# One row spread by TensorE, and one copy of cosine and sine, in place of a wide packed table and a broadcast mask

## What was changed

The mask, the four norm weight rows and the four lambda rows now come as one 4 KB row on one partition, first on ScalarE's DMA queue. TensorE multiplies a row of ones by its two halves into the two banks `TURNS`, ahead of the first key pass, and VectorE copies the banks to `mask` and `spread_row` ahead of the first tile. Cosine and sine come once each (32 values for each token) in a load of 128 KB; GpSimd turns the sign of one part of the weights and broadcasts over the two halves as it multiplies.

```diff
-CS_AT, QKW_AT, LAM_AT = 0, 2 * ST * DK, 2 * ST * DK + 4 * DK
-PACK_B = LAM_AT + 4 * DK
+ROPE = DK // 2
+PACK_B = 2 * ST * ROPE
+MASK_AT, QKW_AT, LAM_AT = 0, SEQ, SEQ + 4 * DK
+ROW_LEN = LAM_AT + 4 * DK
...
-    staged = at("staged", res, [P, PACK_B])
+    row_in = at("row_in", res, [1, ROW_LEN])
+    spread_row = at("spread_row", res + 4 * K, [P, ROW_LEN - SEQ])
+    angles = at("angles", res + 6 * K, [P, 2, ST, ROPE])
+    ones_row = at("ones_row", res + 7 * K, [1, P])
...
@@ sync
                 if ORDER[u] == "T2":
-                    sp.dma_start(staged[:, :], pack_b).then_inc(s_staged, 16)
-                    sp.dma_start(mask[:, :], mask_row[0, :].partition_broadcast(P)).then_inc(s_staged, 16)
+                    sp.dma_start(angles[:, :, :, :].rearrange("p n t e -> p (n t e)"), pack_b).then_inc(s_angles, 16)
                 load(u)
@@ gpsimd
-            pool.wait_ge(s_staged, 16 * 2)
-            cs = staged[:, CS_AT:QKW_AT].rearrange("p (n t e) -> p n t e", n=2, t=ST)
-            qk_w = staged[:, QKW_AT:LAM_AT].rearrange("p (n w e) -> p n w e", n=2, w=2)
+            qk_w = spread_row[:, 0:4 * DK].rearrange("p (w n h e) -> p w n h e", w=2, n=2, h=2)
+            pool.wait_ge(s_const, 2)
+            pool.tensor_scalar(qk_w[:, :, 1, 0, :], qk_w[:, :, 1, 0, :], -1.0, None, ALU.mult).then_inc(s_tables, 1)
+            pool.wait_ge(s_angles, 16)
+            pool.wait_ge(s_tables, 1)
             for n in range(2):
-                weight = qk_w[:, 1, n, :].unsqueeze(1).to_broadcast([P, ST, DK])
-                pool.tensor_tensor(rope_k[:, n, :, :], cs[:, n, :, :], weight, ALU.mult).then_inc(s_tables, 1)
-            pool.tensor_tensor(rope_q[:, :, :], cs[:, :, 0, :], qk_w[:, 0, :, :], ALU.mult).then_inc(s_tables, 1)
+                angle = angles[:, n, :, :].unsqueeze(2).to_broadcast([P, ST, 2, ROPE])
+                weight = qk_w[:, 1, n, :, :].unsqueeze(1).to_broadcast([P, ST, 2, ROPE])
+                dst = rope_k[:, n, :, :].rearrange("p t (h e) -> p t h e", h=2)
+                pool.tensor_tensor(dst, angle, weight, ALU.mult).then_inc(s_tables, 1)
+            angle = angles[:, :, 0, :].unsqueeze(2).to_broadcast([P, 2, 2, ROPE])
+            dst = rope_q[:, :, :].rearrange("p n (h e) -> p n h e", h=2)
+            pool.tensor_tensor(dst, angle, qk_w[:, 0, :, :, :], ALU.mult).then_inc(s_tables, 1)
@@ scalar
+            act.dma_start(row_in[:, :], row).then_inc(s_row, 16)
             act.dma_start(cols[:, :], pack_a).then_inc(s_cols, 16)
@@ vector
+            dve.memset(ones_row[:, :], 1.0).then_inc(s_onerow, 1)
...
+            dve.wait_ge(s_bcast, 2)
+            dve.tensor_copy(mask[:, :], bank[:, TURNS[0], :]).then_inc(s_const, 1)
+            dve.tensor_copy(spread_row[:, :], bank[:, TURNS[1], :]).then_inc(s_const, 1)
             dve.wait_ge(s_cols, 16)
@@ tensor
+            pe.wait_ge(s_row, 16)
+            pe.wait_ge(s_onerow, 1)
+            for n in range(2):
+                pe.matmul(bank[:, TURNS[n], :], ones_row[:, :], row_in[:, n * SEQ:(n + 1) * SEQ], start=True,
+                          stop=True).then_inc(s_bcast, 1)
+
             key_pass(0)
```

More of the change, by code:

```diff
@@ L214, in rope_tables @@
     cos, sin = np.cos(angle), np.sin(angle)
-    both = np.stack([np.concatenate([cos, cos], 1), np.concatenate([-sin, sin], 1)]).astype(np.float32)
-    return np.ascontiguousarray(both.reshape(2, ST, P, DK).transpose(2, 0, 1, 3))
+    both = np.stack([cos, sin]).astype(np.float32)
+    return np.ascontiguousarray(both.reshape(2, ST, P, ROPE).transpose(2, 0, 1, 3))
 def key_mask(order, core):
@@ L227, in halo_keep, with build @@
     return keep
-def build(nc, x_turned, x_rows, w_v, w_in, w_out, w_gate, w_up, w_down, pack_a, pack_b, mask_row, out):
+def build(nc, x_turned, x_rows, w_v, w_in, w_out, w_gate, w_up, w_down, pack_a, pack_b, row, out):
     K = 1024
@@ L350, in build @@
     s_cols = sem("columns_loaded")
-    s_staged = sem("staged_loaded")
+    s_angles = sem("rope_angles_loaded")
+    s_row = sem("row_loaded")
+    s_onerow = sem("ones_row_made")
+    s_bcast = sem("row_spread")
+    s_const = sem("spread_row_taken_out")
     s_raw = [sem(f"w_raw_loaded{n}") for n in range(len(PLACES))]
@@ L491, in load @@
                 if PLACES[n][0] == "res" and TURN[u] == 1:
-                    sp.wait_ge(s_tables, 3)
+                    sp.wait_ge(s_tables, 4)
                     sp.wait_ge(s_lam, 2)
@@ L846, in _ @@
                 if k == 8:
-                    lam_in = staged[:, LAM_AT:PACK_B].rearrange("p (n e) -> p n e", n=4)
-                    dve.wait_ge(s_staged, 32)
+                    lam_in = spread_row[:, LAM_AT - SEQ:ROW_LEN - SEQ].rearrange("p (n e) -> p n e", n=4)
+                    dve.wait_ge(s_const, 2)
                     dve.tensor_tensor(lam_in[:, 0:4:2, :], lam_in[:, 0:4:2, :], lam_in[:, 1:4:2, :], ALU.mult).then_inc(s_lam, 1)
@@ L983, in _ @@
             dve.tensor_copy(halo[:, :, HALO:2 * HALO], own[:, :, OWN:OWN + HALO]).then_inc(s_halo, 1)
-            dve.wait_ge(s_tables, 3)
+            dve.wait_ge(s_tables, 4)
             for n in range(ST):
@@ L1557 @@
                                  halo_keep(core), np.zeros((P, PACK_A - KEEP_AT - 1), np.float32)], axis=1)
-        pack_b = np.concatenate([rope_tables(order).reshape(P, 2 * ST * DK), np.tile(qk[None], (P, 1)),
-                                 np.tile(lam[None], (P, 1))], axis=1)
+        row = np.concatenate([key_mask(order, core), qk, lam])[None, :]
         maps.append({"x_turned": in_halves(turned), "x_rows": in_halves(by_rows), **shared, "pack_a": np.ascontiguousarray(pack_a),
-                     "pack_b": np.ascontiguousarray(pack_b), "mask_row": key_mask(order, core)[None, :]})
+                     "pack_b": rope_tables(order).reshape(P, PACK_B), "row": np.ascontiguousarray(row, dtype=np.float32)})
     nc = bass.Bass("TRN2", target_bir_lowering=False, dynamic_dma_scratch_size=1024)
```

## The program it belongs to

```python
q = rope(rms_norm(q, q_norm_w[l]), cos, sin)
k = rope(rms_norm(k, k_norm_w[l]), cos, sin)
lam = exp(sum(lambda_q1 * lambda_k1)) - exp(sum(lambda_q2 * lambda_k2)) + lam_init
sc = where(mask, (q @ k) * scale, -1e30)
p = softmax(sc);  a = p[:, :, 0] - lam * p[:, :, 1]
# rope: t1, t2 = halves of t;  out = concat([t1*c - t2*s, t2*c + t1*s])
```

## Baseline

| | before |
|---|---|
| median of 3 runs | 673.0 us (671.11 to 674.05) |
| profiled execution | 674.7 us, span 673.2 us on its slowest core |
| spans of the 8 cores | 665.2 to 673.2 us |
| granted TensorE clock | 0.987 to 0.997 |
| TensorE matmul busy | 537.2 us (80%) |
| VectorE, ScalarE, GpSimd busy | 155.7, 130.4, 21.0 us |
| DMA | 215.77 MB, 321 GB/s mean, SyncE's queue 96.5% of 16 engines' span |
| `staged` | 512 KB, 15.2 us from issue to landing |
| `mask` | 256 KB, 18.5 us from issue to landing |
| `cols` | 64 KB on ScalarE's queue, 6.3 us from issue to landing |

### One profiled run, no edit

One profiled execution on the slowest core, in us unless ns is written; L12 is line 12 of the kernel. 1 busy time (PEld: TensorE's weight loads), 2 busy tenths in 40 slices (PEclk: granted clock), 3 DMA queues, 4 the chain that ended last, 5 costly groups with the idle time before them and its releaser, 6 DMA issues.

```text
span 673.2 us, 7471 instructions; the slowest of 8 cores (665.2 to 673.2 us)
## 1 busy us (share of the span) xinstructions
PE 537.2 (80%) x2606; PEld 245.4 (36%) x2606; DVE 155.7 (23%) x268; ACT 130.4 (19%) x231; POOL 21.0 (3%) x31
## 2 busy tenths in 40 slices
PE   3999999999999999799998675766666656656665
PEld 2875677532247668233332221212212111111111
DVE  3787655744122110321111001001001000000000
ACT  5682343222123121322111001011011000000000
POOL 0100100200102000000000000000000000000000
PEclk9999999999999999799999999899999999999998
DMA  7999987999999999999999999999999999999995
GB/s 231 302 332 314 341 280 236 272 338 338 318 341 342 315 341 355 314 345 339 314 342 326 324 342 332 335 340 325 337 344 327 336 340 327 333 332 326 335 329 180
DMA packets 56900, 215.77 MB, mean 321 GB/s; under 512 B 3488, under 2 KB 3616, under 8 KB 56864
## 3 DMA queue, kind: packets, MB, share of 16 engines
q1 hardware_dynamic: 56720, 215.23, 96.5%
q10 hardware_dynamic: 144, 0.07, 0.1%
HBM read 214.76 MB, written 0.52 MB: 320 GB/s over the span
## 4 chain that ended last, share of the span: by engine, by line
PE 47%; DMA 38%; SPq 10%; DVE 2%; issue 2%; ACT 1%; DVEq 0%; ACTq 0%
DMA w_raw<-in_w_down 22%; PE bank L1343 19%; PE bank L1165 12%; SPq L517 10%; DMA w_raw<-in_w_gate 9%; DMA w_raw<-in_w_up 6%; PE bank L1420 2%; PE bank L1370 2%; PE bank L1435 2%; PE bank L1421 2%; PE bank L1422 2%; DMA w_raw<-in_w_in 1%; PE bank L1248 1%; PE bank L1309 1%; PE bank L1357 0%
## 5 line engine op out<-in xcount | busy, mean ns | idle before, releaser
L1343 PE MATMUL bank<-w_raw,fn 128*64 128x512 f32 x704 | 166.6, 608 | 58.1 <-DMA w_raw<-in_w_up 32.0
L1343 PE MATMUL bank<-w_raw,hid 128*64 128x512 f32 x344 | 84.3, 607 | 52.9 <-DMA w_raw<-in_w_down 52.9
L1343 PEld LDWEIGHTS bank<-w_raw,fn 128*64 128x64 f32 x704 | 51.6, 138 | 164.6 <-issue 164.3
L642 ACT ACTIVATE bottom<-bank 64x512 f32<-64x512 f32 x37 | 22.0, 594 | 321.7 <-PE bank L1343 289.5
L1343 PEld LDWEIGHTS bank<-w_raw,hid 128*64 128x64 f32 x344 | 25.0, 136 | 110.6 <-issue 110.6
L1165 PE MATMUL bank<-wh,xh 128*128 128x512 f32 x128 | 51.1, 407 | 12.5 <-ACT wh L609 11.3
L1343 PE MATMUL bank<-w_raw,own 128*64 128x512 f32 x256 | 60.4, 602 | 0.0
L1165 PE MATMUL bank<-w_lo,xh 128*128 128x512 f32 x128 | 49.7, 397 | 0.0
L1165 PE MATMUL bank<-wh,w_lo 128*128 128x512 f32 x128 | 49.5, 395 | 0.0
L879 DVE TENSOR_TENSOR u_nat<-bank,bottom 64x512 f32<-64x512 f32 x11 | 7.5, 683 | 107.9 <-ACT bottom L642 107.9
L1343 PE MATMUL bank<-w_raw,mix 128*64 128x512 f32 x128 | 31.1, 630 | 1.1 <-DVE mix L1119 1.1
(11 more groups left out here) (155 smaller groups left out, 389.8 us busy)
## 6 DMA issues: line engine op xcount, KB each, us to landing
w_raw<-in_w_gate SPq DMA_DIRECT2D x44, 1024.0 KB, 22.4
w_raw<-in_w_up SPq DMA_DIRECT2D x44, 1024.0 KB, 22.1
w_raw<-in_w_down SPq DMA_DIRECT2D x43, 1024.0 KB, 12.7
w_raw<-in_w_in SPq DMA_DIRECT2D x39, 1024.0 KB, 18.4
w_raw<-in_w_out SPq DMA_DIRECT2D x16, 1024.0 KB, 22.6
w_raw<-in_w_v SPq DMA_DIRECT2D x8, 1024.0 KB, 21.9
w_raw<-in_x_rows SPq DMA_DIRECT2D x4, 1024.0 KB, 22.2
w_raw<-in_x_turned SPq DMA_DIRECT2D x3, 1024.0 KB, 20.6
```

Of the source, the lines that this page charges most:

```text
L642: act.activation(bottom[:, n % 2, :], bank[OWN:P, BANK[b], :], ACT.Copy).then_inc(s_bottom, 1)
L1343: ins = pe.matmul(bank[rows, BANK[b], :], operand[:, skip + k, 0:OWN], w[:, kk * NB:(kk + 1) * NB], start=k < 2 and (first if k == 0 else ...
```

## Expected

Until about 135 us TensorE was taken to bound the kernel, behind it the weight stream. With the loads' saving nearly all absorbed, 673.0 - 0.45 - 0.5 gave 672.0 us, range 669.0 to 674.3 us.

## On the chip

About level: a run takes 0.45% more time than it did.

| | before | after |
|---|---|---|
| median of 11 runs | 672.8 us (671.10 to 711.86) | 676.6 us (672.16 to 679.16) |
| ratio of the compared runs | | 1.0045, 95% interval 1.0026 to 1.0064 |
| profiled execution, slowest core's span | 674.7 us, 673.2 us | 676.86 us, 675.3 us |
| TensorE matmul busy | 537.2 us | 561.1 us |
| DMA | 215.77 MB | 215.12 MB |

The change makes the kernel 0.45% slower, about 3 us. Executions in which a die fell well behind (701.1 and 711.9 us before, none after) are left out of every ratio and, unless "all executions" is said, of every count and mean here.

What follows compares the result with a forecast made beforehand.

Steps and rivals of the forecast that it cites:

- the sum itself: Whole kernel: 673.0 us less 0.45 us and 0.5 us of TensorE time gives 672.0 us.
- late arrival of the row: Start: single-partition row lands near 11 us, pushing the TensorE-bound stretch about 4 us, to 677 us; slower by over 0.5%: 0.09.
- The loads' saving is absorbed: From 84 to 135 us: units up to 3.7 us earlier turn nearly all into longer buffer waits, the queue already idling 9.4 us.
- The broadcast makes the dip near 20 us: From 15 to 27 us: the 256 KB broadcast perhaps causes the DMA rate's dip to 109-184 GB/s; removing it gives another 1.7 us.
- 0.45 us from an earlier stream: From 34 to 50 us: TensorE's idle 0.45 us, VectorE awaiting ScalarE's rounded tile, goes as the stream comes earlier.
- 0.5 us from a TensorE that has already run: First key products: four took 2.04 us; with two matmuls already run on TensorE, an estimated 0.5 us is gained.
- The spreading fits ahead of the first tile: Start: two spread matmuls and two copies, about 0.7 us each, fit ahead of 11.26 us if the row lands with the columns.
- The columns' delay is absorbed by ScalarE: Start: the row is queued ahead of the columns; ScalarE's idle time behind its first tile absorbs that delay.

Runs made afterwards that it cites:

- run 120: Not a run label but a matmul count: from 236 to 253 us core 2's TensorE ran 120 matmuls in the kernel before, 94 in the changed kernel.

## Looking back

### Why the prediction was wrong

It forecast 672.0 us, 669.0 to 674.3 us, and no change beyond 0.5% as the likely case. The ratio of 1.0045 puts the kernel at about 675.8 us, above the range, though within 0.5%.

**The main cause: TensorE's granted clock.** With the change pairs of neighbouring cores fall more often to a clock of 0.81, for some 160 us at a time, and the core that ends last is mostly one of them (in 8 of 11 executions, and in 7 of 12 of the second set of runs). In the profiled execution core 2 fell at about 230 us, when TensorE is still the limit, ran 94 matmuls from 236 to 253 us where it had run 120, freed buffers later, so that the queue's rate from 253 to 300 us was 306 in place of 327 GB/s, and took 675.3 us where it had taken 671.2 us. At 215 us it had been 0.7 us late, at the start of the next stage 10.5 us. Of the eleven executions with the change the six in which the mean clock of one pair was near 0.905, as with two such stretches, took 677.2 us on average, the other five 674.2 us, and the only one without a low pair 672.5 us, beside 672.8 us for the kernel before. How often the kernel before fell in that comparison isn't known beyond one execution.

In a second set of runs 12 of 48 pairs were low with the change and 1 of 80 without (7 of 92 over all executions). The executions with a low pair took 681.6 us and the three without 679.25 us, where the kernel before took 679.5 us. So the slowest core is as early as in the old kernel when no pair falls, as far as three executions can say, and the low clock is enough for the ratio of 1.0023. On a chip on which nearly all pairs of either kernel were low, 9 of 20 were low twice with the change and 3 of 24 without, and the ratio of 1.0018 (0.9990 to 1.0047) shows no sure difference.

That low pairs come more often with the change is measured on two chips; by what path the change brings it isn't. With the saving of loads alone, the mask and weights being constants, no pair of 48 was low. With the row and the matmuls alone added to the old kernel the ratio was 1.0004, and 10 of 24 pairs were low beside 14 of 40 of the old kernel. With the two copies kept and the matmuls left out the ratio was 1.0035 (1.0011 to 1.0059), with constants for operands again, so the matmuls are not shown to be the cause.

The Trainium skill, page "TensorE: Matmul & The Clock Gate", section "Seeing it yourself", describes a peak-current limiter that takes a whole die to 13/16 of the clock when several of its cores run dense matmuls. The level agrees, 13/16 being the 0.81 of these rows. The extent doesn't: cores 2 and 3 were at 0.81 from 230 to 270 us while cores 0 and 1 of the same die were at 1.00. The measurement decides: here it takes a pair.

**The step that failed** is the sum itself, 673.0 - 0.45 - 0.5 us, with late arrival of the row as its only way to a slower kernel. It took the clock as given and put it at nothing without a reason: the rows that it rested on showed 1.00 up to 135 us, and nothing was asked about the stretch from 230 us on, where TensorE is still full and the clock can take time away. A term for it, about 1 to 2 us for a pair that falls once (for the longer core of a pair 679.4 beside 677.3 us in the second set of runs, or 671.9 beside 670.6 us in the first comparison) and about 5 us for one that falls twice (675.6 beside 670.6 us there), was missing, and so was a rival with that price.

**The loads' saving is absorbed: right in its outcome.** It said that units landing up to 3.7 us earlier would turn into a longer wait for buffers. With the saving alone the kernel took 1.0001 (0.9987 to 1.0016) of the old time, and in the trace after the change core 2's queue moved 12.5 MB from 84 to 135 us where it had moved 14.4 MB. The longer idle time of the queue isn't shown: its DMA share rose in two of the three windows (0.71 and 0.80 before, 0.89 and 0.97 after).

**The broadcast makes the dip near 20 us: right, but not for every core.** With the packed table gone and two broadcasts in place of the mask's one, the rate of one core fell to 68 to 191 GB/s for nine slices of 0.3 us, and all eight cores had the dip; in the changed kernel, which has no broadcast, no core had it. In the kernel before seven of eight cores had it, and five of eight when the row and the matmuls were added to that kernel.

**0.45 us from an earlier stream: missed.** TensorE was busy 15.55 of the 16 us from 34 us on in both kernels, and on core 2 VectorE waited 0.61 us for ScalarE's rounded tile where it had waited 0.60 us. ScalarE itself had waited 0.71 us for a matmul of TensorE, in both kernels, so no load stands in that chain and an earlier one can't shorten it.

**0.5 us from a TensorE that has already run: missed.** The first four recorded key matmuls took 2.04 us with and without the two spread matmuls, which had ended at 6.4 us, 3.9 us ahead of them.

**The spreading fits ahead of the first tile: right. The columns' delay is absorbed by ScalarE: missed.** The row landed by 2.7 us, the matmuls took 3.75 us and the copies ended at 7.8 us, 2.5 us before VectorE's first key operation, so the rival of a late row didn't happen. But the columns, queued behind the row, let ScalarE start at 8.6 us on average where it had started at 6.3 us, and TensorE's first key product came at 10.0 us where it had come at 8.9 us. The forecast had read the start from core 3 (11.3 us), the latest of the eight. At 215 us the cores were 0.5 us later on average. In the second set of runs cores at full clock ended 0.8 us later on average (675.2 beside 674.4 us); that the columns' delay is the reason isn't shown, and the slowest core at full clock was no later.

### What to carry to other kernels

Taking a load out ahead of a stretch in which the queue waits for buffers can be worth nothing, as 640 KB were here; look first where the DMA share next falls below 1. And in an all-core kernel read the granted clock of every core before explaining a difference of half a per cent: when TensorE is the limit a low clock is a cost of its own, which no list of removed and added work shows, and chips differ so much in it that both kernels have to be run on the same one. Small extra matmuls are best put where TensorE is idle: two of them took 3.75 us ahead of the first tile and were done 3.9 us before TensorE was needed, and with them inside the key pass (1.98 us, with the copies behind them) cores at full clock ended 3.8 us later. What such a row delays is the load queued behind it: put it behind the one that the first engine waits for (no run here tried that). And read a start on every core: the eight began their first product between 7.6 and 11.3 us, and the slowest core was not like the others.

### What was unexpected of the hardware

- The clock falls in pairs of neighbouring cores (0-1, 2-3, 4-5, 6-7), to 0.81, and comes back after some 160 us (about 230 to 390 us on core 2), while TensorE is still busy (47.3 of 50 us from 350 us on).
- The same pair falls again and again: cores 4 and 5 in all six cases of a double fall in the first comparison, cores 2 and 3 in 8 of 12 falls in the second set of runs.
- How often differs between three chips: 1 of 80 pairs, 14 of 40 and 23 of 24 were low with the very same kernel before.
- A fall from 300 us on, where the weight stream is the limit, takes little: in the changed kernel's profiled execution cores 4 and 5, at 0.81 from about 340 to 500 us, took 668.7 and 666.4 us, where they had taken 665.2 and 668.8 us at full clock before, half a microsecond more on average.
- A fall early on costs far more: on the chip with the most falls core 0 of the changed kernel was at 0.81 from about 25 to 180 us, and again from about 380 to 530 us, and took 691.5 us, beside 668.7 and 672.2 us for cores 2 and 3 at full clock.
- Two DMA broadcasts of one row to 128 partitions held a core's queue to 68 to 191 GB/s for 2.7 us, and one held most cores' but not all; two TensorE products with a row of ones spread the same 4 KB in 3.75 us on an otherwise idle engine.
